# The MLP's down passes in another order, and the last pass's norm statistics between its products

## The chip, the cores and the metric

The kernel runs on one core of one Trainium2 chip. The metric is the device time of one execution in microseconds (us), the median of several runs; lower is better. TensorE, VectorE, ScalarE and GpSimd are PE, DVE, ACT and POOL in the rows, SyncE is SP.

## The reference, cut to what matters

The program computes two residual blocks over 1024 tokens of width 1024 and then a third one with attention. The change touches the MLP of the first two layers and the norms that follow it:

```python
for i in range(DEPTH):                       # DEPTH = 2
    ...
    x = x + g1[:, None, :] * y               # y: a pooling mixer in layer 0, a gated spatial mixer in layer 1
    h = modulate(rmsnorm(x, norm_mlp_g[i]), sh2, sc2)
    x = x + g2[:, None, :] * sq_relu_mlp(h, mlp_w1[i], mlp_w2[i])

def sq_relu_mlp(h, w1, w2):                  # w1 1024 x 4096, w2 4096 x 1024
    return jnp.square(jax.nn.relu(h @ w1)) @ w2
```

After layer 0 comes the rmsnorm and modulation of layer 1's mixer; after layer 1 come the final rmsnorm of the first model and, at once, the rmsnorm of the second (one joint norm in the kernel).

## The kernel before, in words

**Number format.** Every large product is made in three matmuls of split numbers: high part by high part, high by low, low by high (`product`, L2696 to L2698 in the rows). ACT copies the high part (`..._hi`), DVE subtracts it from the source for the low part (`..._lo`).

**Up phase.** `w1` is taken in 16 column chunks ("pairs" below). Two are made by `first_up`; then `fast` runs 14 times (`p` = 0 to 13) and makes one chunk of squared hidden values in 7 products instead of 8 (a Strassen-Winograd scheme: operands S1 to S4 are sums of blocks of the weight, T1 to T4 sums of blocks of the right side; products accumulate in banks A, B, C, D). `first_sums` makes T1, T3, T2, T4 of the first two chunks, on DVE, inside `fast` 0 and at the end of `fast` 4. `hidden_sum` makes them for the other chunks: on DVE for all but the last two (each is made one `fast` later), on POOL for those. All seven right sides of each chunk go to DRAM (`hidden`) and come back later as raw tiles.

**Down passes.** `passes` runs 18 times (`t` = 0 to 17). Pass `t` works on output block `o` = `PASSES[t][0]` (256 rows of the result) over the pairs `PASSES[t][1]` to `PASSES[t][2]`, so it has 7 products `q` of 2, 3 or 4 pairs each:

```python
PASSES = ((0, 0, 2), (1, 0, 3), (2, 0, 4), (3, 0, 4), (0, 2, 6), (1, 3, 7), (2, 4, 8), (3, 4, 8), (0, 6, 10),
          (1, 7, 11), (2, 8, 12), (3, 8, 12), (0, 10, 14), (1, 11, 14), (0, 14, 16), (2, 12, 16), (1, 14, 16),
          (3, 12, 16))
PRODUCTS = (("S1", "T1", "D", True), ("A11", "B11", "A", True), ("S2", "T2", "B", True), ("S3", "T3", "C", True),
            ("A12", "B21", "A", False), ("A22", "T4", "C", False), ("S4", "B22", "D", False))
```

Passes 0, 14 and 16 are the short ones. While TensorE makes product `q` of pass `t`, the others prepare pass `t + 1`, always in this order per `q`: DVE evicts the bank of product `q` (`evict`: into X with the gate, L2373, or into the running sum `UT`, L2367), then makes the low part of operand `q` of pass `t + 1` (`pass_lo`, L2290), then the low parts of raw tiles (`right_lower`, L2298). ACT makes the high parts in the same order (`pass_hi` L1620, `right_hi` L1626), and for the first pass of each output block it copies bank A to `UT` after product 1 (L1638). POOL makes the weight sums S1, S3, S2, S4 of pass `t + 1` (`pass_sums`, L1354). `S_sum` is one buffer for S1, S2 and S4, so S1 of a pass waits until all low parts of the pass before it are made (`ps_lo`). TensorE waits before product 4 of a block's first pass for the `UT` copy (`u_begun`), before product 5 for the eviction of product 3 (C1) and before product 6 for that of product 0 (D1).

Which raw tiles are prepared in which product is set by `right_steps(t)`: a table by hand, tile `q` of a new pair in product `q`, of a second new pair two products later. The list of `t` = -1 is the preparation inside the last `fast`; what is left of it (T4 and B22 of pair 1) comes first in pass 0.

**SyncE's queue** is also in an order by hand. In the last `fast` it loads the weights of pass 0 and 1, 8 raw tiles, stores the hidden sums, then reloads rows 0, 1 and 2 of X (512 KB each, L1042) and goes on to stores and raw tiles 12 and 13; pass 0 begins with the 1 MB of weights for pass 2 and raw tile 14, which is T1 of pair 2.

**The norm behind it.** In passes 16 and 17 ACT squares the finished 16 half-rows of X (`SQUARED`, `block_square`). In layer 0 POOL adds the first seven squares of each token half (`add_squares`, L1308) and TensorE sums over the partitions (`stat`, L2737), all behind the last product: for half 0 the sum and the eighth square, then for half 1. In layer 1 every square has its own `stat` (`both_stats`), ten of them between products and six behind the last. ACT takes the root (`deviation`), DVE the reciprocal (`invert`), TensorE spreads it over the columns of a bank (`spread`, L2767), and DVE and ACT make the normed tiles from it (L2161, L1543, L2169), on which the next stage's products wait.

## Time and profile before

| what | value |
| --- | --- |
| median of 3 runs | 2494.8 us (2494.01 to 2497.07) |
| the profiled execution's own time | 2492.86 us |
| its span in the profile | 2490.8 us |
| mean granted TensorE clock | 0.981 of full |
| PE busy | 2395.5 us, 96% of the span |
| DVE / ACT / POOL busy | 68% / 45% / 20% |
| PE's share of the chain that ended last | 85% |
| HBM traffic | 154 GB/s over the span |

The span is that of the profiled execution; its own time is 2.1 us longer, and the median of the runs is 1.9 us above that. A matmul's duration in the rows overlaps its neighbours', so what a stretch of matmuls takes is read from start to start.

### The profile page before, as it was taken

The page shows a single profiled execution, that of the slowest core. Times are in us where ns is not written, and L with a number is a line of the kernel's source. Part 1 is how long each engine was busy: PE and PEld are TensorE (multiplying, and loading weights), DVE is VectorE, ACT ScalarE, POOL GpSimd, SP SyncE. Part 2 cuts the span into 40 slices and gives each one's busy share as a digit, 9 for nine tenths or more (in the row PEclk, how much of TensorE's full clock was granted, in tenths as well). Part 3 has the DMA queues.
Part 4 walks back from the last instruction along what each step waited for, and adds up shares of the span by engine and source line. Part 5 has one row for each costly group of instructions (what it writes and reads, how often), then busy time and mean ns, then how long its engine had stood idle before and what let it go on. Part 6 is the DMA issues. An engine that isn't in the chain of part 4 may idle for free.

```text
span 2490.8 us, 32717 instructions
## 1 busy us (share of the span) xinstructions
PE 2395.5 (96%) x11232; PEld 1943.3 (78%) x11232; DVE 1699.9 (68%) x2706; ACT 1116.5 (45%) x1946; POOL 503.2 (20%) x439
## 2 busy tenths in 40 slices
PE   7999999899998999999999899999999999999998
PEld 2578888688877888887888688878788897886677
DVE  7787877787777555267866677785651226998873
ACT  2355445444433223245555543342321226887850
POOL 0200001333333000200000333331010003557731
PEclk9899999899998999999999899999999999999999
DMA  8716655755435730434543764441444472336521
GB/s 310 270 56 210 225 204 195 265 166 164 135 101 165 223 104 18 150 112 156 186 169 131 256 197 135 153 131 34 152 139 133 148 188 73 87 98 171 159 68 68
DMA packets 272393, 380.13 MB, mean 153 GB/s; under 512 B 63601, under 2 KB 173297, under 8 KB 272241
## 3 DMA queue, kind: packets, MB, share of 16 engines
q1 hardware_dynamic: 272240, 378.17, 47.0%
q8 instruction: 87, 1.43, 0.2%
q14 instruction: 66, 0.53, 0.1%
HBM read 277.44 MB, written 106.69 MB: 154 GB/s over the span
## 4 chain that ended last, share of the span: by engine, by line
PE 85%; DVE 5%; POOL 3%; issue 3%; ACT 2%; DMA 2%; SPq 0%; POOLq 0%; DVEq 0%; ACTq 0%
PE banks L2696 22%; PE banks L2698 22%; PE banks L2697 22%; PE banks L3254 2%; PE banks L3272 2%; PE banks L2781 2%; DMA stage<-hidden 1%; POOL probs L1419 1%; PE banks L3039 1%; PE banks L3041 1%; PE banks L3040 1%; PE banks L3241 1%; PE banks L3242 1%; PE banks L2845 1%; PE banks L2737 1%
## 5 line engine op out<-in xcount | busy, mean ns | idle before, releaser
L2696 PE MATMUL banks<-Hhi,Whi 128*128 128x512 f32 x1760 | 700.1, 398 | 41.6 <-ACT UT L1638 12.9
L2697 PE MATMUL banks<-Hlo,Whi 128*128 128x512 f32 x1760 | 691.1, 393 | 0.0
L2698 PE MATMUL banks<-Hhi,Wlo 128*128 128x512 f32 x1760 | 691.0, 393 | 0.0
L2696 PEld LDWEIGHTS banks<-Hhi,Whi 128*128 128x128 f32 x1760 | 334.3, 190 | 121.3 <-issue 42.9
L2698 PEld LDWEIGHTS banks<-Hhi,Wlo 128*128 128x128 f32 x1760 | 334.0, 190 | 71.1
L2697 PEld LDWEIGHTS banks<-Hlo,Whi 128*128 128x128 f32 x1760 | 334.4, 190 | 70.6 <-issue 2.4
L2696 PE MATMUL banks<-T,Whi 128*128 128x512 f32 x720 | 281.5, 391 | 0.0
L2698 PE MATMUL banks<-T,Wlo 128*128 128x512 f32 x720 | 280.7, 390 | 0.0
L2697 PE MATMUL banks<-T,Whi 128*128 128x512 f32 x720 | 280.6, 390 | 0.0
L2373 DVE SCALAR_TENSOR_TENSOR X<-banks,mod,X 128x512 f32<-128x512 f32 x180 | 134.3, 746 | 94.2 <-PE banks L2698 93.8
L1419 POOL TENSOR_SCALAR probs<-probs,rden 128x1024 f32<-128x1024 f32 (+2 forms) x128 | 118.7, 928 | 336.8 <-DVE rden L2639 327.4
L1620 ACT ACTIVATE Whi<-stage 128x512 fp32r<-128x512 f32 (+2 forms) x144 | 83.6, 582 | 170.0 <-PE banks L2698 165.4
L2698 PEld LDWEIGHTS banks<-T,Wlo 128*128 128x128 f32 x720 | 135.4, 188 | 28.4
L2697 PEld LDWEIGHTS banks<-T,Whi 128*128 128x128 f32 x720 | 135.5, 188 | 28.1
L2696 PEld LDWEIGHTS banks<-T,Whi 128*128 128x128 f32 x720 | 135.6, 188 | 27.8
L1364 POOL TENSOR_TENSOR slot<-slot,slot 128x512 f32<-128x512 f32 x16 | 22.2, 1385 | 635.2 <-ACT slot L1720 633.1
L1620 ACT ACTIVATE Whi<-S_sum 128x512 fp32r<-128x512 f32 (+2 forms) x108 | 63.1, 584 | 180.7 <-POOL S_sum L1354 94.0
L2644 DVE TENSOR_TENSOR PTl<-banks,PTh 128x512 fp32r<-128x512 f32 (+2 forms) x256 | 135.2, 566 | 6.2 <-ACT PTh L1917 5.4
L3254 PEld LDWEIGHTS banks<-const,probs 128*128 128x128 f32 x800 | 88.6, 140 | 56.6 <-DVE PTl L2644 22.5
L1917 ACT ACTIVATE PTh<-banks 128x512 fp32r<-128x512 f32 (+2 forms) x256 | 119.5, 504 | 28.3 <-PE banks L3254 25.7
L3254 PE MATMUL banks<-const,probs 128*128 128x128 f32 x800 | 117.1, 279 | 14.2 <-POOL probs L1419 8.5
L2004 DVE TENSOR_TENSOR Wlo<-stage,Whi 128x2048 fp32r<-128x2048 f32 x27 | 61.9, 2292 | 86.2 <-ACT Whi L1504 86.1
(259 smaller groups left out, 4196.4 us busy)
## 6 DMA issues: line engine op xcount, KB each, us to landing
stage<-w SPq DMA_DIRECT2D x58, 1024.0 KB, 6.9
stage<-hidden SPq DMA_DIRECT2D x224, 256.0 KB, 3.7
hidden<-slot SPq DMA_DIRECT2D x196, 256.0 KB, 2.1
stage<-ada_w SPq DMA_DIRECT2D x48, 1024.0 KB, 6.4
x_saved<-X SPq DMA_DIRECT2D x32, 512.0 KB, 4.1
stage<-w_in SPq DMA_DIRECT2D x13, 1024.0 KB, 6.3
X<-x_saved SPq DMA_DIRECT2D x24, 512.0 KB, 6.4
stage<-sgu_in SPq DMA_DIRECT2D x8, 1024.0 KB, 6.0
```

Of the source, the lines that this page charges most:

```text
L1419: nc.gpsimd.tensor_scalar(out=row, in0=row, scalar1=rden[:, u % 4:u % 4 + 1], scalar2=1.0, op0=ALU.mult, op1=ALU.mult).then_inc(probs_scal ...
L1620: nc.scalar.activation(pass_columns(t, operand_at(base, q)[0]), pass_source(T, t, q), ACT.Copy).then_inc(ps_hi, 1)
L1917: nc.scalar.activation(probs_t(PTh, u, kind, first, m), TP[:, g, 0:m * P] .rearrange("p (k q) -> p k q", q=P), ACT.Copy).then_inc(th_done, 1)
L2004: ins = nc.vector.tensor_tensor(Wlo[:, w % 2, at], stage[:, u % STAGES, at], Whi[:, w % 2, at].bitcast(F32), ALU.subtract)
L2373: nc.vector.scalar_tensor_tensor(out=x, in0=source, scalar=gate[:, k:k + 1], in1=x, op0=ALU.mult, op1=ALU.add).then_inc(evicted, 1)
L2644: nc.vector.tensor_tensor(probs_t(PTl, u, kind, first, m), TP[:, g, 0:m * P].rearrange("p (k q) -> p k q", q=P), probs_t(PTh, u, kind, fir ...
L2696: nc.tensor.matmul(out_bank, whi, xhi, start=start, stop=False, skip_group_check=onto)
L2697: nc.tensor.matmul(out_bank, whi, xlo, start=False, stop=False, skip_group_check=onto)
L2698: return nc.tensor.matmul(out_bank, wlo, xhi, start=False, stop=stop, skip_group_check=onto)
L2781: ins = nc.tensor.matmul(row_bank(cc, h), c_act[:, 2 * q + k:2 * q + k + 1], stage[:, u % STAGES, k * D + h * H:k * D + (h + 1) * H], star ...
L3254: ins = nc.tensor.transpose(TP[:, g, k * P:(k + 1) * P], PE_[:, u % 2, a:a + P], con("ident"))
L3272: ins = nc.tensor.matmul(OB[:, g % 2, :], VT[:, e, k, :], x[:, g % 2, k, :], start=k == tiles[0] and x is PTh, stop=k == tiles[-1] and x i ...
```

## The change

It has five parts, and both layers run all of them except where one is named.

1. `first_sums` moves from DVE to POOL, for both units, at the start of `fast` 0 and `fast` 4.
2. On POOL, S1 and S3 of pass `t + 2` are made right behind S4 of pass `t + 1`. For this S4 goes to a block of the weight tile (block 0, 0) and not to `S_sum`, and S1 waits for the third low part of the pass before, not for the seventh. The hidden sums of the last pair move from pass 0 to pass 1; those of the pair before it are interleaved with S1 to S4 of pass 0.
3. In pass 0, the raw tiles of pair 2 are prepared two products later than before, and the two leftover tiles of pair 1 behind operand 0 of pass 1. Rows 0 and 1 of X are reloaded in `fast` 7; in the last `fast`, raw tiles 12 and 13 are each loaded one store later. ACT waits in pass 2 for the store of T3 before it copies `UT`.
4. The last pass makes its products in the order 1, 2, 3, 4, 5, 0, 6, with evictions and squares to match.
5. The statistics of half 0, its root and its reciprocal come between products 0 and 6 of the last pass, and its `spread` right behind product 6. In layer 0, POOL adds six squares per half, not seven, and TensorE takes the last two as they are (3 `stat` a half). In layer 1, all but two of the 16 `stat` are made before the last product.

```diff
...
 SIDES = tuple(p[1] for p in PRODUCTS)
+LAST_ORDER = (1, 2, 3, 4, 5, 0, 6)
...
         for q in range(len(SIDES)):
-            steps[min(q + 2 * n, len(SIDES))].append((p, q))
+            steps[min(q + 2 * n + (2 if t == 0 else 0), len(SIDES))].append((p, q))
...
+def order_of(t):
+
+    return LAST_ORDER if t == NPASS - 1 else range(len(SIDES))
+
...
     now = [] if name == "A1" and t == FIRST_PASS[o] else [(t, name)]
-    short = t > 0 and t - 1 in LAST_PASS and PASSES[t - 1][2] - PASSES[t - 1][1] < 3
-    if short and 1 <= q < 4:
+    if t == NPASS - 1:
+        return now + {1: [(t - 1, "U21")], 2: [(t - 1, "U22")], 3: [(t - 1, "U12"), (t, "U21")], 5: [(t, "U22")],
+                      0: [(t, "U12")]}.get(q, [])
+    if t - 1 == LAST_PASS[0] and 1 <= q < 4:
         now.append((t - 1, ("U22", "U21", "U12")[q - 1]))
-    if t in LAST_PASS and PASSES[t][2] - PASSES[t][1] > 2 and q > 3:
+    if t == LAST_PASS[2] and q > 3:
         now.append((t, ("U22", "U21", "U12")[q - 4]))
...
-SQUARED = {}
+SQUARED = {2: {(NPASS - 1, 1): (4, 5, 6, 7), (NPASS - 1, 2): (8, 9), (NPASS - 1, 3): (10,), (NPASS - 1, 4): (11, 12),
+               (NPASS - 1, 5): (13,), (NPASS - 1, 0): (14,)},
+           4: {(NPASS - 1, 1): (0, 1, 2, 3), (NPASS - 1, 2): (4, 5, 6, 7), (NPASS - 1, 3): (8,),
+               (NPASS - 1, 4): (9, 10, 11, 12), (NPASS - 1, 5): (13,), (NPASS - 1, 0): (14,)}}
...
+                if p == PAIRS // 2:
                     sync.wait_ge(sums_lo, 16 * (l + 1))
                     for j in range(4):
                         sync.wait_ge(f_stored[1][j], 16 * (1 if j == 2 else 2) * (l + 1))
                     reload_row(0)
                     reload_row(1)
+                if last:
                     sync.wait_ge(mod_done, T("mod"))
                     reload_row(2)
                 store_block(p, g, 0)
+                store_block(p, g, 1)
                 if last:
                     load_raw(T, l, RAW + 4)
-                store_block(p, g, 1)
+                store_block(p, g, 2)
                 if last:
                     load_raw(T, l, RAW + 5)
-                store_block(p, g, 2)
 
...
-                            pool.wait_ge(ps_lo, 7 * n)
+                            pool.wait_ge(ps_lo, 7 * n - 4)
+                            pool.wait_ge(ps_sums, 4 * n)
...
-                        pool.wait_ge(ps_lo, 7 * n + 3)
-                        out, a, b, op = pass_columns(t, S_sum[:]), pass_block(T, t, 0, 1), pass_columns(t, S_sum[:]), ALU.subtract
+                        pool.wait_ge(ps_lo, 7 * n + 2)
+                        out, a, b, op = pass_block(T, t, 0, 0), pass_block(T, t, 0, 1), pass_columns(t, S_sum[:]), ALU.subtract
                     nc.gpsimd.tensor_tensor(out, a, b, op).then_inc(ps_sums, 1)
...
+                if p == 0:
+                    first_sums(T, l, 0)
+                if p == 4:
+                    first_sums(T, l, 1)
                 if last:
+                    pass_sums(T, l, 0, ("S1", "S3"))
                     hidden_sum(T.n["f"] - 1, 0)
                     hidden_sum(T.n["f"] - 1, 1)
-                    pass_sums(T, l, 0, ("S1", "S3"))
+                    pass_sums(T, l, 0, ("S2",))
                     hidden_sum(T.n["f"] - 1, 2)
+                    pass_sums(T, l, 0, ("S4",))
                     hidden_sum(T.n["f"] - 1, 3)
-                    pass_sums(T, l, 0, ("S2", "S4"))
+                    pass_sums(T, l, 1, ("S1", "S3"))
...
                 if t + 1 < NPASS:
-                    pass_sums(T, l, t + 1, ("S1", "S3", "S2"))
-                    for n in range(4 if t == 0 else 0):
-                        hidden_sum(g, n)
-                    pass_sums(T, l, t + 1, ("S4",))
+                    pass_sums(T, l, t + 1, ("S2", "S4"))
+                for n in range(4 if t == 1 else 0):
+                    hidden_sum(g, n)
+                if t + 2 < NPASS:
+                    pass_sums(T, l, t + 2, ("S1", "S3"))
...
-                if t == 0:
-                    for p, q in right_steps(-1)[len(SIDES)]:
-                        right_hi(T, l, p, q)
-                for q in range(len(SIDES)):
-                    act.wait_ge(pass_done, 7 * (NPASS * l + t) + q + 1)
+                for q in order_of(t):
+                    act.wait_ge(pass_done, done_by(l, t, q))
                     if q == 1 and t == FIRST_PASS[o]:
+                        if t == 2:
+                            act.wait_ge(t_stored["T3"], 16 * PAIRS * (l + 1))
                         nc.scalar.activation(UT[:, o, :], fast_bank("A", t), ACT.Copy).then_inc(u_begun, 1)
...
+                    if t == 0 and q == 0:
+                        for p, r in right_steps(-1)[len(SIDES)]:
+                            right_hi(T, l, p, r)
...
+                    if t == NPASS - 1 and q == 0:
+                        deviation(T, "blocks", 0, then == 4)
+                    for i in SQUARED[then].get((t, q), ()):
+                        block_square(T, l, i, then)
+                for p, r in steps[len(SIDES)]:
                     right_hi(T, l, p, r)
...
                         dve.wait_ge(w_hi, T("w", 1))
                         nc.vector.tensor_tensor(Wlo[:, T.n["w"] % 2, :], stage[:, T.n["u"] % STAGES, :],
                                                 Whi[:, T.n["w"] % 2, :].bitcast(F32), ALU.subtract).then_inc(unit_done, 1)
+                    if t == NPASS - 1 and q == 0:
+                        invert(T, 0, then == 4)
                 for p, r in steps[len(SIDES)]:
                     right_lower(T, l, p, r)
...
+            def block_stats(T, hf):
+
+                pe.wait_ge(sum_done, T("s", adds("blocks", 9 + 2 * hf)))
+                stat(T, hf, sums("blocks", hf), True, False, order="blocks")
+                for i in (12 + 2 * hf, 13 + 2 * hf):
+                    pe.wait_ge(sq_done, T("q", i + 1))
+                    stat(T, hf, sq_tile("blocks", i), False, i % 2 == 1, order="blocks")
+
...
-                        first_seven(T, order, hf)
-                        eighth(T, order, hf)
+                    block_stats(T, 1)
...
-                spread(T, 0, B7)
+                if order != "blocks":
+                    spread(T, 0, B7)
...
+                    if t == NPASS - 1 and q == 6:
+                        spread(T, 0, B7)
+                    if t == NPASS - 1 and then == 4 and q != 1:
+                        for i in SQUARED[then].get((t, LAST_ORDER[LAST_ORDER.index(q) - 1]), ()):
                             both_stats(T, i)
+                    if t == NPASS - 1 and then == 2 and q == 0:
+                        block_stats(T, 0)
 
...
```

**TensorE, last pass of layer 0 and what follows it.** Before, from the last matmul of product 6 on:

```order
L2698 MATMUL banks<-Hhi,Wlo 128x512
L2737 MATMUL banks<-ones,UT 128x1 x4
L2737 MATMUL banks<-ones,stage 128x1 x4
L2737 MATMUL banks<-ones,UT 128x1 x4
L2737 MATMUL banks<-ones,stage 128x1 x4
L2767 MATMUL banks<-const,rstd 128x128 x8
L3039 MATMUL banks<-Whi,Hhi 128x512
```

Now, from the last matmul of product 0 on (`T_77` is T1; L2721 to L2723 are product 6):

```order
L2723 MATMUL banks<-T_77,Wlo 128x512
L2762 MATMUL banks<-ones,UT 128x1 x4
L2762 MATMUL banks<-ones,stage 128x1 x8
L2721 MATMUL banks<-Hhi,Whi 128x512
...
L2723 MATMUL banks<-Hhi,Wlo 128x512
L2800 MATMUL banks<-const,rstd 128x128 x4
L2762 MATMUL banks<-ones,UT 128x1 x4
L2762 MATMUL banks<-ones,stage 128x1 x8
L2800 MATMUL banks<-const,rstd 128x128 x4
L3075 MATMUL banks<-Whi,Hhi 128x512
```

Three of the six `stat` and with them all of half 0's statistics stand ahead of product 6; the first half's spread stands ahead of the second half's statistics.

**ACT, pass 0 of layer 0.** Before (L1626 is a raw tile's high part, `T_77` that of tile 14; L1620 an operand of pass 1):

```order
L1626 ACTIVATE Hhi<-stage 128x512 x2
L1620 ACTIVATE Whi<-S_sum 128x384
L1626 ACTIVATE T_77<-stage 128x512
L1638 ACTIVATE UT<-banks 128x512
L1620 ACTIVATE Whi<-stage 128x384
```

Now:

```order
L1658 ACTIVATE Whi<-S_sum 128x384
L1664 ACTIVATE Hhi<-stage 128x512 x2
L1675 ACTIVATE UT<-banks 128x512
L1658 ACTIVATE Whi<-stage 128x384
L1658 ACTIVATE Whi<-S_sum 128x384
L1664 ACTIVATE T_77<-stage 128x512
```

The copy to `UT` stands ahead of tile 14 and two operands ahead of it too; the two leftover tiles of pair 1 still stand before the copy.

**DVE, `fast` 0 of layer 0.** Before (`first_90` are the sums of chunk 0, `U_89` and `U_88` the joins of bank B and C):

```order
L2256 TENSOR_TENSOR S_sum<-S_sum,stage 128x512
L2228 TENSOR_TENSOR first_90<-first_90 128x512 x2
L2235 TENSOR_TENSOR Wlo<-stage,Whi 128x512
L2273 TENSOR_TENSOR U_89<-banks,U_88 128x512
L2228 TENSOR_TENSOR first_90<-first_90 128x512 x2
L2235 TENSOR_TENSOR Wlo<-S_sum,Whi 128x512
L2256 TENSOR_TENSOR S_sum<-stage,S_sum 128x512
L2273 TENSOR_TENSOR U_88<-banks,U_89 128x512
```

Now:

```order
L2285 TENSOR_TENSOR S_sum<-S_sum,stage 128x512
L2264 TENSOR_TENSOR Wlo<-stage,Whi 128x512
L2302 TENSOR_TENSOR U_89<-banks,U_88 128x512
L2264 TENSOR_TENSOR Wlo<-S_sum,Whi 128x512
L2285 TENSOR_TENSOR S_sum<-stage,S_sum 128x512
L2302 TENSOR_TENSOR U_88<-banks,U_89 128x512
```

The four sums ahead of the second join are gone from DVE.

## Rows read from the trace of the kernel before

**Rows 1.** The page, first line.
```profile
span 2490.8 us, 32717 instructions
```

**Rows 2.** PE's waits over the whole span: who waited for whom, us in total, times, longest.
```profile
PE banks L2696 <- ACT UT L1638: 12.9, 2, 7.1
PE banks L2696 <- DVE X L2373: 12.3, 7, 3.5
...
PE banks L2696 <- DVE U L2273: 7.3, 3, 3.1
```

**Rows 3.** PE timeline, pass 0, layer 0: start, us, instruction, [idle before it <- releaser].
```profile
454.25 0.77 PE L2696 MATMUL banks<-Hhi,Whi 128*128 128x512 f32 x1 [5.81 <-ACT UT L1638]
454.81 0.63 PE L2697 MATMUL banks<-Hlo,Whi 128*128 128x512 f32 x1
455.24 0.63 PE L2698 MATMUL banks<-Hhi,Wlo 128*128 128x512 f32 x1
...
460.66 0.77 PE L2696 MATMUL banks<-Hhi,Whi 128*128 128x512 f32 x1 [3.51 <-DVE X L2373]
```

**Rows 4.** Busy time by stretch: PE, PEld, DVE, ACT, POOL, then PEclk, DMA share, GB/s.
```profile
454.00:460.00 6.00, 2.90 (x6) 1.82 (x6) 5.80 (x7) 3.94 (x9) 4.76 (x4) 0.50 1.04 410
```

**Rows 5.** The chain that ended last, pass 0, layer 0: start, us, what.
```profile
445.03 7.94 DMA stage<-hidden
```

**Rows 6.** ACT timeline, pass 0, layer 0.
```profile
452.99 0.63 ACT L1626 ACTIVATE T<-stage 128x512 fp32r<-128x512 f32 x1 [2.97 <-DMA stage<-hidden]
453.52 0.58 ACT L1638 ACTIVATE UT<-banks 128x512 f32<-128x512 f32 x1
```

**Rows 7.** DVE's waits from 444.3 to 475.7 us (passes 0 and 1, layer 0).
```profile
DVE Hlo L2298 <- ACT Hhi L1626: 2.5, 2, 1.9
DVE T L2298 <- ACT T L1626: 2.2, 1, 2.2
```

**Rows 8.** Single lines of the program: ns min/median/max, first and last start.
```profile
L2298 DVE TENSOR_TENSOR T<-stage,T x96: 675/680/1787, 429.2 to 1663.5; 128x512 fp32r<-128x512 f32 x96
```
```profile
L2367 DVE TENSOR_TENSOR UT<-banks,UT x64: 676/691/693, 457.5 to 1725.5; 128x512 f32<-128x512 f32 x64
```
```profile
L1364 POOL TENSOR_TENSOR slot<-slot,slot x16: 1267/1348/1563, 424.3 to 1422.2; 128x512 f32<-128x512 f32 x16
```

**Rows 9.** DVE timeline, fast 0, layer 0.
```profile
176.03 1.48 DVE L2228 TENSOR_TENSOR first<-first 128x512 f32<-128x512 f32 x2
...
178.62 1.51 DVE L2228 TENSOR_TENSOR first<-first 128x512 f32<-128x512 f32 x2
...
181.45 0.69 DVE L2273 TENSOR_TENSOR U<-banks,U 128x512 f32<-128x512 f32 x1
```

**Rows 10.** PE timeline, fast 0, layer 0.
```profile
182.28 0.51 PE L2696 MATMUL banks<-Hhi,Whi 128*128 128x512 f32 x1 [3.06 <-DVE U L2273]
```

**Rows 11.** DVE timeline, pass 14, layer 0.
```profile
708.23 1.15 DVE L2290 TENSOR_TENSOR Wlo<-S_sum,Whi 128x512 fp32r<-128x512 f32 x1 [1.26 <-ACT Whi L1620]
```

**Rows 12.** PE timeline, pass 14, layer 0, and pass 16, layer 1.
```profile
713.30 0.47 PE L2696 MATMUL banks<-Hhi,Whi 128*128 128x512 f32 x1 [1.55 <-DVE X L2373]
```
```profile
1704.02 1.08 PE L2737 MATMUL banks<-g_sq,stage 128*128 128x2 f32 x8 [1.93 <-ACT stage L1523]
```

**Rows 13.** PE timeline from the end of layer 0's last pass.
```profile
765.95 0.39 PE L2697 MATMUL banks<-Hlo,Whi 128*128 128x512 f32 x1
766.18 0.39 PE L2698 MATMUL banks<-Hhi,Wlo 128*128 128x512 f32 x1
771.56 1.87 PE L2737 MATMUL banks<-ones,UT 128*128 128x1 f32 x8 [4.99 <-POOL UT L1308]
...
783.77 0.77 PE L3039 MATMUL banks<-Whi,Hhi 128*128 128x512 f32 x1
```

**Rows 14.** PE timeline from the end of layer 1's last pass.
```profile
1740.88 5.68 PE L2737 MATMUL banks<-g_sq,stage 128*128 128x2 f32 x48
```
```profile
1752.12 0.76 PE L2696 MATMUL banks<-Hhi,Whi 128*128 128x512 f32 x1 [3.65 <-DVE Hlo L2169]
```

97 lines of the change are left out of this document (43 added, 54 removed).

## Prediction, made before the changed kernel ran

> **What bounds the kernel now.** I read the page first: the span is 2490.8 us [rows 1] and TensorE is busy for 96% of it, so only what makes TensorE wait, or run at a lower clock, is worth anything. Then who waits for whom [rows 2]. In the stages that the change touches TensorE waits 12.9 us for ACT's copies to `UT` (two waits, the longer 7.1), 12.3 us for DVE's evictions into X (seven waits, the longest 3.5) and 7.3 us for DVE's joins (three, the longest 3.1). The same waits in order of time show what they cost. Matmuls start every 0.23 us while TensorE runs on [first two rows of rows 13]. Before product 4 of pass 0 TensorE stands for 5.81 us, and the matmuls after it start 0.43 us apart (454.81 to 455.24); three products' waits later it stands for 3.51 us again [rows 3]. The granted clock of that stretch is 0.50, the 1.2 GHz level of the two [rows 4]. So a wait costs itself and 0.2 us for each matmul that follows at the low level: here 5.8 + 6 × 0.2 for product 4 and 3.5 + 12 × 0.2 for the next two, 12.9 us in layer 0, and as much or a little more in layer 1, whose first wait is 7.1.
>
> Why it waits there is in the chain and on ACT's timeline. The chain rests for 7.94 us on one transfer of a raw tile, until 452.97 [rows 5]. ACT then handles that tile (its gap of 2.97 us ended by the DMA), and the `UT` copy stands behind it in ACT's queue [rows 6]. The DMA queues carry 410 GB/s there with a share of 1.04 [rows 4], so the tile is late because everything is: 1.5 MB of X rows and 1 MB of weights were queued ahead of it.
>
> **The change part by part.** The profiled execution took 2492.9 us, 1.9 below the median of the runs; the sum is made against 2492.9.
>
> (a) *First sums to POOL.* DVE spends 1.48 and 1.51 us on the four sums ahead of the join that TensorE waits for [rows 9]; TensorE's wait is 3.06 us [rows 10]. Without them the join comes 3.0 us earlier and 0.1 of the wait stays. With 8 slow matmuls after it (0.2 each, as in rows 3) that is 3.0 + 1.5 = 4.5; I take 4.3 a layer, both layers have it: **8.6**. Bounds: 6 (POOL's sums are late for the next users) and 9.5 (all of it). The four sums cost POOL about 1.35 us each, the price of the same shape [rows 8]; POOL does nothing else there.
>
> (b) *Passes 0 and 1.* The `UT` copy no longer stands behind tile 14 (two products earlier in the queue), only behind tiles 12 and 13. Two X rows of 512 KB fewer are queued ahead, at 410 GB/s [rows 4] 2.6 us, which brings tile 13 to within about a microsecond of the copy's due time and tile 14 to about 450.4. The 5.8 us wait goes. Next late is DVE: tile 14 is now in DVE's order ahead of the eviction C1 that product 5 waits for, so product 5 starts near 452.5 and not at 449.6: a wait of 2 to 3 us stays, perhaps with slow matmuls. After it the limit is DVE's own work. It was idle 2.5 + 2.2 us for raw tiles between 444.3 and 475.7 [rows 7], and about 2 more in small gaps; of its work, the operations with two SBUF inputs took 1.1 us longer when a POOL operation ran (675 against 1787 ns, while those with a PSUM input stay at 676 to 693) [rows 8], and two of the four hidden sums that did this leave the stretch ahead of the critical eviction: 2.2 us. So DVE can be 4.7 + 2 + 2.2 - 0.7 (the rest of the tile's wait) = 8.2 us earlier, below the 12.9 that TensorE lost. I take 8.3 a layer, **16.6**. Bounds: 8 (half of it, if the tiles come no earlier) and 26 (all). The hidden sums are finished later now, in pass 1, and X row 5 with them: DVE may wait some 3 us for it in pass 2, where it has over 1 us to spare in each product of 2.7 us and nobody waits for it before product 5. I cost that, and the new wait of ACT for the store of T3, at nothing: cover gone, it is up to 3 us a layer.
>
> (c) *S1 and S3 two passes ahead.* In the short passes DVE stands 1.26 us for an operand whose source POOL has only begun [rows 11], and TensorE then 1.55 us for the eviction behind it [rows 12]. X has 12.3 - 2 × 3.5 = 5.3 us of such waits left [rows 2], and pass 16 of layer 1 shows 1.93 us on a square [rows 12], followed by a low clock for six matmuls. Six slow matmuls are 1.2. 5.3 + 1.9 + 1.2 = **8.4**. Bounds 5 and 10 (each restart also costs a little, which I leave out).
>
> (d) *End of layer 0.* From the last matmul (766.18 + 0.23) to the first of the values (783.77) are 17.4 us [rows 13]: 5.0 us are the wait for POOL's last squares, four `stat` at some 1.8 us (the first has 1.87) are 7.2, and 5.2 remain for two spreads and a root and reciprocal. Now three `stat` stand before product 6; I price each at 0.9 (48 rows in 5.68 us in layer 1 make 0.95 for the 8 rows of one [rows 14]), together 2.8. They also cover the eviction D1, which product 6 now waits for at once (0.75 us). Behind the product stand the same 5.2 and three `stat`, 8.0 at most; the old rows ran after an idle stretch, at the low level, and if the spreads halve as the `stat` do, 6.6, which I take. 17.4 - 2.8 - 6.6 = **8.0**. Bounds 5 and 9.5.
>
> (e) *End of layer 1.* From 1740.88 to 1752.12 are 11.2 us [rows 14]. Four of the six `stat` (3.6 us) go in front of the last product, where TensorE still pays for them. Behind it stay one spread (from the end of the 48 rows at 1746.56 to the wait's start at 1752.12 - 3.65 = 1748.47 it was 1.9; half of it at the full clock), two `stat` of 0.9, and part of the 3.65 us of wait, since the first normed tiles are made beside the `stat`: 0.9 + 1.8 + 2.4 = 5.1. 11.2 - 3.6 - 5.1 = **2.5**. Bounds 0 and 4.
>
> The sum is 8.6 + 16.6 + 8.4 + 8.0 + 2.5 = 44.1 us: 2492.9 - 44.1 = 2448.8 for such an execution, 2450.7 or **2451** for the median.
>
> One point against part (a) is seen in rows 8: DVE operations with both inputs in SBUF stretch by 1.1 us beside POOL. The Trainium skill (page "SBUF — State Buffer", section "Who interferes with whom") says the same as a rule: a VectorE instruction with two SBUF inputs and a GpSimd one that reads SBUF exclude each other for a whole instruction. By that rule alone the four sums would block DVE for up to 4 × 1.3 us where they freed 3.0, and (a) would be a loss of 2 us a layer. The sum keeps the gain, since in POOL's queue nothing stands before them, their squares are those of the first chunks, made before `fast` 0, and the operations they may block then are others than the join.
>
> **The rivals.**
> *The tiles stay late* (chance 0.20). Rows 4 and 5 speak for it: the DMA queues are full, 1 MB of weights still goes ahead of tile 14, and raw tile 13 is even issued one store later. Then (b) gives only half, 8 us, and some of (c) is taken by later waits: a gain of 25 to 34, 2461 to 2470.
> *Everything goes* (0.12). The low clock never comes back in pass 0, and the waits of (a) to (e) vanish up to their upper bounds: a gain of 54 to 59, 2436 to 2441.
> *DVE is overloaded, slower* (0.04). S1 and S3 used to run while DVE was standing; two passes ahead they run beside DVE's work with two SBUF inputs. That is 2 operations in each of 17 passes and 2 layers, 68 in all; at 1.1 us each [rows 8] 75 us of DVE time. If all of it came on the path, 75 - 45 = 30 us slower: 2525. It decides once DVE's work for a product passes TensorE's 2.7 us; against it, the number of POOL operations in a pass is as before, and in the long passes TensorE has no wait in rows 2 today, so DVE keeps up there.
> *It does not do what it says* (0.02): the waits move one product on and cost the same, 2490 to 2495. Against it: five separate places would all have to fail.
>
> **How the numbers follow.** The forecast, 2442 to 2460, has 0.62. For eight times in ten I add the near part of both neighbours: 2438 to 2468. Faster by more than 0.2% (5 us, about what this kernel's measurement can tell from no change) are the forecast, the late tiles and the full gain: 0.94; within 0.2%: 0.02; slower: 0.04.
>
> **What would show it.** (a) right: no TensorE wait on a join of about 3 us in `fast` 0 in either layer, and POOL operations on `first` ending before the second join. (b) right: the wait for `UT` is below 1 us, product 5 of pass 0 waits 2 to 3 us for an eviction into X, pass 2 starts about 8 us earlier relative to pass 0. Wrong if tile 14 lands as late as before relative to the start of pass 0, or if TensorE waits in pass 1 or 2, for DVE behind X row 5. (c) right: no wait of over 0.5 us in passes 14 to 16. (d) right: under 10 us from the last matmul to the first of the values, and no TensorE wait over 0.5 us before product 6. (e) right: some 7 to 8 us in place of 11.2, with 16 of the narrow rows (two `stat`) behind the last product. The forecast is wrong as a whole if the up phase or the long passes, which have no waits now, show new ones.

## The result, and the profile after

The changed kernel takes 2474.4 us (median of 4 runs, 2473.96 to 2477.19) against 2495.9 for the kernel before in the same session (2494.01 to 2497.07). The ratio is 0.9917 (95% interval 0.9900 to 0.9934): 21 us faster, where 44 were forecast. The time lies above the forecast of 2442 to 2460, and above the wider range of eight times in ten, which ended at 2468. The span of the profiled execution is 2472.0 us, 18.8 below [rows 1].

The table is the ledger of that difference. A stage is measured from the start of its first matmul to the start of the next stage's first one, in PE's timeline; the last one ends at the first matmul of the values (layer 0) or of the heads (layer 1).

| stage | layer 0: before, after, difference | layer 1: before, after, difference | forecast, both layers |
| --- | --- | --- | --- |
| `fast` 0 (a) | 23.98, 21.77, -2.2 | 23.95, 19.55, -4.4 | -8.6 |
| `fast` 3 | 19.06, 21.73, **+2.7** | 19.04, 23.35, **+4.3** | none |
| last `fast` | 19.18, 19.55, +0.4 | 20.43, 24.37, **+3.9** | none |
| pass 0 (b) | 23.07, 16.09, -7.0 | 23.23, 15.13, -8.1 | -16.6 with pass 1 |
| pass 1 (b) | 14.79, 15.97, +1.2 | 15.05, 15.90, +0.9 | |
| pass 14 (c) | 11.72, 10.70, -1.0 | 11.71, 10.71, -1.0 | -8.4 with pass 16 |
| pass 16 (c), 17 and end (d, e) | 48.59, 39.86, -8.7 | 52.91, 54.76, **+1.9** | -8.0 (d), -2.5 (e) |

Together -17.3; the other 1.5 us are spread over stages that the change leaves alone. All other passes agree to 0.01 us. So nearly every forecast gain came, smaller, and `fast` 3, the last `fast` and layer 1's last passes lost 13.1 us that the forecast did not have.

The expected texts below call the second stage `fast` 4, because POOL's program has the first sums of unit 1 at the start of its `fast` 4. Counted in TensorE's matmuls the stage that grew is `fast` 3 (`p` = 3, from 224.47 to 246.20 us in layer 0); `fast` 4 takes 20.74 us in all four cases. How that comes about is told at POOL's rows.

PE's waits over the whole span after the change (us in total, times, longest), to be read beside [rows 2]:

```profile
PE banks L2721 <- DVE X L2397: 14.5, 8, 4.0
PE banks L2721 <- DVE U L2302: 9.7, 5, 3.4
...
PE banks L2800 <- DVE rstd L2081: 2.9, 3, 1.6
...
PE banks L2721 <- ACT UT L1675: 0.5, 1, 0.5
```

The 12.9 us for `UT` are 0.5 now, as forecast. But the joins (`U`) went up, 7.3 to 9.7, although (a) took two waits of 3.1 out of them, and the evictions into X went up, 12.3 to 14.5. PE's timeline tells where (start, us, instruction, idle before it and releaser). First the places that answer to [rows 3, 10, 12, 13, 14]:

```profile
180.83 0.47 PE L2721 MATMUL banks<-Hhi,Whi 128*128 128x512 f32 x1 [1.23 <-DVE U L2302]
...
240.64 0.47 PE L2721 MATMUL banks<-Hhi,Whi 128*128 128x512 f32 x1 [2.41 <-DVE U L2302]
...
448.65 0.47 PE L2721 MATMUL banks<-Hhi,Whi 128*128 128x512 f32 x1 [0.54 <-ACT UT L1675]
...
454.26 0.77 PE L2721 MATMUL banks<-Hhi,Whi 128*128 128x512 f32 x1 [3.98 <-DVE X L2397]
...
470.39 0.47 PE L2721 MATMUL banks<-Hhi,Whi 128*128 128x512 f32 x1 [1.41 <-DVE X L2397]
...
706.17 0.47 PE L2721 MATMUL banks<-Hhi,Whi 128*128 128x512 f32 x1 [0.91 <-DVE X L2397]
...
736.09 0.47 PE L2721 MATMUL banks<-Hhi,Whi 128*128 128x512 f32 x1 [1.09 <-DVE X L2397]
...
766.58 1.13 PE L2800 MATMUL banks<-const,rstd 128*128 128x128 f32 x8 [0.71 <-DVE rstd L2081]
...
1388.05 0.47 PE L2721 MATMUL banks<-Hhi,Whi 128*128 128x512 f32 x1 [3.44 <-DVE U L2302]
...
1734.48 0.77 PE L2721 MATMUL banks<-Hhi,Whi 128*128 128x512 f32 x1 [2.78 <-DVE Hlo L2210]
```

The wait at 240.64 is new (`fast` 3; the same 2.41 us stand at 1190.46 in layer 1), and the one at 1388.05 was 1.1 us before. Both name a join of DVE. What made DVE late is in its own timeline of `fast` 3:

```profile
233.93 2.60 DVE L2312 TENSOR_TENSOR slot<-slot,slot 128x512 f32<-128x512 f32 x2
236.45 1.77 DVE L2264 TENSOR_TENSOR Wlo<-S_sum,Whi 128x512 fp32r<-128x512 f32 x1
238.33 1.57 DVE L2285 TENSOR_TENSOR S_sum<-stage,S_sum 128x512 f32<-128x512 f32 x1
239.82 0.68 DVE L2302 TENSOR_TENSOR U<-banks,U 128x512 f32<-128x512 f32 x1
```

and in POOL's, which makes the first sums of unit 1 there:

```profile
234.69 2.99 POOL L1393 TENSOR_TENSOR first<-first 128x512 f32<-128x512 f32 x2 [66.23 <-ACT first L1728]
237.85 1.50 POOL L1393 TENSOR_TENSOR first<-first 128x512 f32<-128x512 f32 x1 [0.17 <-POOL first L1393]
```

Three DVE operations with both inputs in SBUF, 0.68 us each when alone, took 1.6 to 1.9 (one of the two in the first row, and the next two). The join with a bank as input took 0.68 as ever. Together 3.1 us, of which TensorE saw 2.4. This is the stretch of [rows 8] in a place in which nobody waited before: there DVE made these four sums from 267.10 us on, behind its last join of `fast` 4.

POOL made them 32 us earlier, in `fast` 3. It had nothing to do for 66.23 us and stood at the sums already, so not their place in its program but what they wait for set the time: the last square of unit 1, which ACT makes in `fast` 3 (L1728). From there on they run beside the operations that make the joins of `fast` 3. The rule of the Trainium skill that the prediction set aside (page "SBUF — State Buffer", section "Who interferes with whom": a VectorE instruction with two SBUF inputs and a GpSimd one that reads SBUF exclude each other) is what these rows show.

The loss in layer 1's last pass looks different. Here PE does not wait at all (three places of its timeline):

```profile
1703.93 4.23 PE L2762 MATMUL banks<-g_sq,stage 128*128 128x2 f32 x32
1708.03 0.77 PE L2721 MATMUL banks<-Hhi,Whi 128*128 128x512 f32 x1
1708.60 0.63 PE L2722 MATMUL banks<-Hlo,Whi 128*128 128x512 f32 x1
1709.03 0.63 PE L2723 MATMUL banks<-Hhi,Wlo 128*128 128x512 f32 x1
...
1712.87 0.63 PE L2723 MATMUL banks<-Hhi,Wlo 128*128 128x512 f32 x1
```

The twelve matmuls of a product start 0.43 us apart where 0.23 is usual. Busy time by stretch (PE, PEld, DVE, ACT, POOL, then the granted clock, DMA share, GB/s) gives the reason; the first row is 32 narrow matmuls, the next ones are the products behind such pieces:

```profile
1696.00:1699.40 3.40, 3.40 (x33) 3.38 (x31) 1.45 (x2) 2.19 (x4) 0.00 (x0) 1.00 0.00 0
1699.40:1703.90 4.50, 4.50 (x15) 3.58 (x15) 0.00 (x0) 0.00 (x0) 0.00 (x0) 0.62 0.00 0
...
1707.90:1713.20 5.30, 5.30 (x14) 4.24 (x14) 0.00 (x0) 0.00 (x0) 0.00 (x0) 0.50 0.01 3
1720.60:1725.00 4.40, 4.40 (x15) 3.51 (x15) 0.00 (x0) 0.00 (x0) 0.00 (x0) 0.63 0.00 0
```

PE is busy for the whole of each stretch, and the clock still falls to the 1.2 GHz level (0.50) behind a piece of 32 `stat` matmuls of two columns each. (0.62 and 0.63 are stretches that were at this level for most of their time.) In the kernel before no more than 16 stood in one piece ahead of a product, and the pass kept its clock:

```profile
1709.00:1736.00 27.00, 27.00 (x143) 23.02 (x143) 12.50 (x19) 8.58 (x13) 1.28 (x1) 1.00 0.01 1
1736.00:1741.00 5.00, 5.00 (x33) 4.39 (x32) 3.53 (x3) 1.15 (x2) 0.00 (x0) 1.00 0.00 0
```

### The profile page after: what moved, and what is told of

It reads as the page before. It is cut to its first block, busy times and chain, and to the rows that moved or that the text cites. A ratio compares the mean times of both kernels' runs of the same rounds, so it can differ in the third digit from the quotient of the medians.

```text
span 2472.0 us, 32746 instructions
## 1 busy us (share of the span) xinstructions
PE 2393.0 (97%) x11248; PEld 1943.4 (79%) x11248; DVE 1712.7 (69%) x2690; ACT 1117.1 (45%) x1946; POOL 521.4 (21%) x453
## 4 chain that ended last, share of the span: by engine, by line
PE 86%; DVE 6%; issue 3%; POOL 2%; ACT 1%; DMA 1%; SPq 0%; DVEq 0%; POOLq 0%; ACTq 0%
PE banks L2721 22%; PE banks L2723 22%; PE banks L2722 22%; PE banks L3290 2%; PE banks L3308 2%; PE banks L2814 2%; PE banks L3075 1%; PE banks L3076 1%; PE banks L3077 1%; PE banks L3277 1%; PE banks L2762 1%; PE banks L3278 1%; PE banks L2876 1%; POOL probs L1456 1%; DMA stage<-hidden 1%
## 5 line engine op out<-in xcount | busy, mean ns | idle before, releaser
L2721 PE MATMUL banks<-Hhi,Whi 128*128 128x512 f32 x1760 | 700.0, 398 | 33.3 <-DVE X L2397 14.5
L2723 PE MATMUL banks<-Hhi,Wlo 128*128 128x512 f32 x1760 | 691.0, 393 | 0.0
L2721 PEld LDWEIGHTS banks<-Hhi,Whi 128*128 128x128 f32 x1760 | 334.3, 190 | 112.5 <-issue 32.2
L2723 PEld LDWEIGHTS banks<-Hhi,Wlo 128*128 128x128 f32 x1760 | 333.8, 190 | 70.8
L2721 PE MATMUL banks<-T,Whi 128*128 128x512 f32 x720 | 282.1, 392 | 0.0
L2723 PE MATMUL banks<-T,Wlo 128*128 128x512 f32 x720 | 281.4, 391 | 0.0
L1658 ACT ACTIVATE Whi<-stage 128x512 fp32r<-128x512 f32 (+2 forms) x180 | 105.0, 583 | 225.9 <-PE banks L2723 225.9
L2723 PEld LDWEIGHTS banks<-T,Wlo 128*128 128x128 f32 x720 | 135.8, 189 | 28.5
L2721 PEld LDWEIGHTS banks<-T,Whi 128*128 128x128 f32 x720 | 136.0, 189 | 28.1
L2319 DVE TENSOR_TENSOR Wlo<-stage,Whi 128x512 fp32r<-128x512 f32 (+2 forms) x180 | 135.9, 755 | 4.9 <-ACT Whi L1658 4.3
L1372 POOL TENSOR_TENSOR S_sum<-stage 128x512 f32<-128x512 f32 (+2 forms) x36 | 48.3, 1341 | 421.5 <-DMA stage<-w 397.4
```

Of the source, the lines that this page charges most:

```text
L1658: nc.scalar.activation(pass_columns(t, operand_at(base, q, t)[0]), pass_source(T, t, q), ACT.Copy).then_inc(ps_hi, 1)
L2319: nc.vector.tensor_tensor(pass_columns(t, lo), pass_source(T, t, q), pass_columns(t, hi).bitcast(F32), ALU.subtract).then_inc(ps_lo, 1)
L2721: nc.tensor.matmul(out_bank, whi, xhi, start=start, stop=False, skip_group_check=onto)
L2723: return nc.tensor.matmul(out_bank, wlo, xhi, start=False, stop=stop, skip_group_check=onto)
```

## The experiments

Each has 4 runs beside the kernel before, and a profile; ratios are to the kernel before, and differences of stages are between the profiled executions, against the changed kernel's. How far a stage varies is read from the kernels that don't differ in it: 0.05 us where TensorE has no wait, up to 1.7 where it has one (the clock behind the wait comes and goes), 2 in layer 1's last `fast`, and from -3.2 to +1.6 in layer 1's last pass and end. Stages that aren't named stayed within that.

### Do POOL's sums block DVE? (`fast` 3 and `fast` 0)

**e1_unit1_dve.** In POOL's `fast` the two lines of `p == 4` go; in DVE's they come back behind the last step:

```diff
                 after(6)
+                if p == 4:
+                    first_sums(T, l, 1, SUMS_MADE)
```

> The changed kernel, with the four first sums of unit 1 back on DVE, behind the last operation of fast 4, as in the kernel before; unit 0's stay on POOL. Theory (POOL and DVE exclude each other): the changed kernel's new wait of TensorE in fast 4, 2.41 us in either layer, comes from three DVE operations with both inputs in SBUF that took 1.6 to 1.8 us in place of 0.68 while POOL made these sums. Then the wait goes in both layers, fast 4 takes 19.04 us in both (21.7 and 23.4 in the changed kernel), and the time is 2474.4 - 7.0 = 2467.4. Rival (the wait is due to the raw weights or stores of that stage, which the change also moved): it stays, 2474.

Measured: 2470.0 us (2467.4 to 2470.9), ratio 0.9902 (0.9886 to 0.9919). `fast` 3 takes 19.04 us in both layers, 2.7 and 4.3 less, and has no wait. DVE's timeline there, in which the same three kinds of operation are short again:

```profile
234.39 1.51 DVE L2323 TENSOR_TENSOR slot<-slot,slot 128x512 f32<-128x512 f32 x2
235.81 0.68 DVE L2275 TENSOR_TENSOR Wlo<-S_sum,Whi 128x512 fp32r<-128x512 f32 x1
236.60 0.69 DVE L2296 TENSOR_TENSOR S_sum<-stage,S_sum 128x512 f32<-128x512 f32 x1
237.21 0.68 DVE L2313 TENSOR_TENSOR U<-banks,U 128x512 f32<-128x512 f32 x1
```

The exclusion theory holds to 0.1 us in the stage. The whole time fell by 4.4 between the medians and not by 7; the two ratios' intervals overlap, and in the profiled execution the last passes of both layers, which the edit leaves alone, took 2.1 us more.

**e5_gap.** As e1, and unit 0's sums on DVE too, but in a place in which it stood: ahead of operand 4 of the first weight.

```diff
             def ops(T, base, qs):
+                if qs[0] == 4:
+                    first_sums(T, g // PAIRS, 0, SUMS_MADE)
                 for q in qs:
```

> The changed kernel, with all first sums on DVE: unit 1's behind fast 4 as in the kernel before, unit 0's ahead of operand 4's weight, where DVE stands for 2.76 us in layer 0 (from 162.7) and 5.4 us in layer 1. Theory (exclusion; DVE needs 0.6 to 0.7 us for a sum alone, POOL takes 1.3 and up to 1.1 of DVE's time with each that meets a DVE operation with both inputs in SBUF): the four sums fit into the gap, TensorE's waits of 0.94 and 1.23 us in fast 0 of layer 0 go (DVE's 1.82 and 1.78 us operations there are back at 0.68), fast 0 takes 19.1 to 19.6 us in both layers (21.8 and 19.55 in the changed kernel), and fast 4 takes 19.04: 2474.4 - 7.0 - 2.4 = 2465.0. Rival (the first tiles' stores are not done when DVE comes to the sums, DVE waits and the operands 4 to 6 come late): fast 0 as long as in the changed kernel or up to 2 us longer, 2467 to 2471.

Measured: 2466.3 us (2465.0 to 2468.5), ratio 0.9888 (0.9871 to 0.9904). In the changed kernel DVE's operations of that place were

```profile
165.48 1.82 DVE L2264 TENSOR_TENSOR Wlo<-stage,Whi 128x512 fp32r<-128x512 f32 x1 [2.76 <-ACT Whi L1737]
167.23 2.38 DVE L2245 TENSOR_TENSOR X<-X 128x512 f32<-128x512 f32 x2
```

and with the sums in the gap

```profile
163.31 3.13 DVE L2266 TENSOR_TENSOR first<-first 128x512 f32<-128x512 f32 x4
166.36 0.69 DVE L2273 TENSOR_TENSOR Wlo<-stage,Whi 128x512 fp32r<-128x512 f32 x1
166.96 1.29 DVE L2241 TENSOR_TENSOR X<-X 128x512 f32<-128x512 f32 x2
```

Two stretched operations (1.82 and some 1.78) are gone, `fast` 0 of layer 0 takes 19.8 us in place of 21.77, and layer 1's, where POOL's sums met nothing, stays at 19.5. So in layer 0 these 2 us of (a)'s gain were eaten by the same exclusion, in operations ahead of the join and not in the join. (A wait of 0.45 us for a join stays in e5.)

### Does the clock fall behind narrow rows? (last pass)

**e2_narrow_spread.** The same `stat` matmuls in pieces of 8 or 16, some between the four chunks of a product:

```diff
+                        if t == NPASS - 1 and then == 4 and p == p0 + 1:
+                            for i in {3: (2, 3), 4: (6, 7), 0: (11, 12)}.get(q, ()):
+                                both_stats(T, i)
...
-                        for i in SQUARED[then].get((t, LAST_ORDER[LAST_ORDER.index(q) - 1]), ()):
+                        for i in {2: (0, 1), 3: (4, 5), 4: (8,), 5: (9, 10), 0: (13,), 6: (14,)}[q]:
```

and in layer 0 one `stat` behind the first chunk of the sixth product made, one behind its third, one behind it.

> The changed kernel, with TensorE's narrow rows (the stat groups) in the last pass spread: in layer 1 no more than 16 rows in one piece where there were three pieces of 32, some of them between the four chunks of a product, and in layer 0 eight, eight and eight in and behind the sixth product in place of 24 behind it. The same rows are computed. Theory (the clock falls behind a long piece of narrow rows): the products behind the pieces of 32 rows start a matmul every 0.37 to 0.44 us for 12 matmuls, where 0.23 to 0.24 is usual, 5.2 us in layer 1 and 1.6 in layer 0; the kernel before had at most 16 rows in a piece and 0.24 behind them. Spread, the products run at 0.24: 2474.4 - 6.8 = 2467.6. Rival A (it is the share of narrow rows in the pass and not the length of a piece): the clock is as low, no change within 1 us. Rival B (a stat in the middle of a product stands in front of its square and waits): a new wait of 1 to 3 us in the last pass takes part of it back, 2469 to 2471.

Measured: 2469.0 us (2466.0 to 2470.0), ratio 0.9900 (0.9883 to 0.9916). Layer 1's last pass and end are 6.3 us shorter (37.6 for 43.9), and 6.3 in each of the four later kernels with this edit; the eleven without it lie between 40.7 and 45.5. Layer 0's are 0.8 shorter, which is within what the others show. Busy time by stretch, the same products and the same narrow rows:

```profile
1696.00:1700.90 4.90, 4.90 (x40) 4.61 (x38) 1.45 (x2) 2.19 (x4) 0.00 (x0) 1.00 0.00 0
1700.90:1707.20 6.30, 6.30 (x46) 5.79 (x45) 2.25 (x3) 2.44 (x2) 0.00 (x0) 1.00 0.00 0
1707.20:1712.30 5.10, 5.10 (x28) 4.37 (x28) 2.95 (x2) 2.19 (x4) 0.00 (x0) 1.00 0.02 3
```

The clock stays at the upper level (2.4 GHz) through pieces of 16. Rival A falls: the number of narrow rows in these products is the same, only the pieces are shorter. Rival B's wait did not come. In layer 0 the expected 1.6 us could not be shown.

All the profiles together say how sure the effect is. The twelve without this edit (the changed kernel and eleven runs) have three pieces of 32 each, and behind 32 of these 36 the next product was at the low level for most of its twelve matmuls; behind the other four it kept the clock (two in e4, one each in e12 and e16). Behind the piece of 24 in layer 0 the clock fell in seven of the twelve (in the changed kernel it was 0.62 from 757.8 to 762.3) and held in five. In the five with this edit it fell once, behind a piece of 8 in layer 0 of e18 (0.63), and never in layer 1's last pass until TensorE waits behind its last product. So short pieces make the fall rare, they don't rule it out.

### What shortened passes 14 and 16?

**e8_one_ahead.** POOL makes S1 and S3 one pass ahead again:

```diff
-                    pass_sums(T, l, t + 1, ("S2", "S4"))
+                    pass_sums(T, l, t + 1, ("S1", "S3", "S2", "S4"))
...
-                if t + 2 < NPASS:
-                    pass_sums(T, l, t + 2, ("S1", "S3"))
```

> The changed kernel, with POOL making S1 and S3 one pass ahead again, S2 and S4 behind them in the same pass, as before the change (S4 still goes into the block of A11, hidden sums stay in pass 1). Theory (my term c, now sized by the two traces: 1.0 us in pass 14, 1.3 in pass 16 of layer 0 and 1.0 in pass 14 of layer 1): the waits in passes 14 and 16 are 1.5 and 1.5 to 2 us again in place of 0.9 and 1.1, 3.5 to 4.5 us over both layers, 2478 to 2479. Rival (POOL's operations two passes ahead only moved where they meet DVE, and passes 14 and 16 gained by the other parts of the change, the evictions' order): 2474, no difference over 1 us.

Measured: 2476.7 us (2470.1 to 2479.4), ratio 0.9928 (0.9904 to 0.9952). PE's waits in passes 14 and 16 of layer 0 did not move, 0.91 and 1.10:

```profile
707.16 0.47 PE L2718 MATMUL banks<-Hhi,Whi 128*128 128x512 f32 x1 [0.91 <-DVE X L2394]
...
737.09 0.47 PE L2718 MATMUL banks<-Hhi,Whi 128*128 128x512 f32 x1 [1.10 <-DVE X L2394]
```

My theory of (c) falls for these passes. (In layer 1 the last `fast`, which has two sums fewer in this run, is 2.3 us shorter and pass 0 2.4 longer.) What the edit leaves in is that S4's operand no longer lies in `S_sum`, so S1 of the next pass need not wait for the last low part.

**e11_s_sum_late.** e8, and those waits as before:

```diff
-                            pool.wait_ge(ps_lo, 7 * n - 4)
+                            pool.wait_ge(ps_lo, 7 * n)
...
-                        pool.wait_ge(ps_lo, 7 * n + 2)
+                        pool.wait_ge(ps_lo, 7 * n + 3)
```

> The run e8_one_ahead (S1 and S3 one pass ahead, which left the waits of passes 14 and 16 at 0.91 and 1.09 us), and on top of it POOL's waits for the buffer of the sums as in the kernel before: S1 waits for all seven splits of the pass before it in place of three, S4 for three in place of two. Nothing else differs. Theory (term c's gain did not come from S1 and S3 being two passes ahead but from S4's operand leaving the buffer of the sums, which lets POOL begin S1 four splits earlier): the waits of passes 14 and 16 are 1.5 us again, passes 14 take 11.7 us (10.7) in both layers and pass 16 of layer 0 12.2 (10.86): 3.3 us slower than e8_one_ahead, profiled span 2476.5. Rival (the order of evictions in the short passes was the cause): no difference over 0.5 us, 2473.

Measured: 2480.0 us (2479.6 to 2482.7), ratio 0.9949 (0.9933 to 0.9966).

```profile
710.82 0.47 PE L2718 MATMUL banks<-Hhi,Whi 128*128 128x512 f32 x1 [1.55 <-DVE X L2394]
...
738.85 0.47 PE L2718 MATMUL banks<-Hhi,Whi 128*128 128x512 f32 x1 [0.57 <-DVE UT L2388]
742.01 0.47 PE L2718 MATMUL banks<-Hhi,Whi 128*128 128x512 f32 x1 [1.55 <-DVE X L2394]
```

These are the waits of [rows 12] to 0.01 us. Pass 14 is 1.0 us longer and pass 16 1.3 in both layers, all that (c) brought there. The cause is that POOL need not wait so long for the buffer, not the distance; the rival, the order of the evictions, is the changed kernel's here too and falls.

### The last `fast` and passes 0 and 1

Here one number is given per layer: the sum of last `fast`, pass 0 and pass 1, since what one loses another can give back. Before it was 57.0 and 58.7 us, in the changed kernel 51.6 and 55.4. The three runs above that change nothing from there on (e1, e2, e5) show 0.2 to 1.4 more in layer 0 and -0.2 to 1.2 in layer 1, so less than about 1.4 us says nothing.

**e3_hidden_first.** POOL's order in the last `fast` as before: hidden sums 0 and 1, then S1 and S3, hidden sums 2 and 3, S2 and S4.

> The changed kernel, with POOL's order in the last fast as before: hidden sums 0 and 1 first, then S1 and S3, hidden sums 2 and 3, S2 and S4 (and behind them S1 and S3 of pass 1, as in the changed kernel). Theory (exclusion): the changed kernel's wait of 3.44 us for a join in the last fast of layer 1 is there because POOL waits for the weights with the four hidden sums queued behind, and these then meet DVE's splits of raw tiles (five operations of 1.5 to 1.8 us for 0.68). With hidden sums 0 and 1 in the time in which DVE stands, layer 1's last fast takes 20.4 us again (24.4) and layer 0's 19.1 (19.45); pass 0 keeps its gain: 2474.4 - 4.3 = 2470.1. Rival (the new order is what brought the tiles of pass 0 early, since the stores of hidden sums go in front of raw loads): pass 0 loses 2 to 5 us a layer, 2474 to 2480.

Measured: 2472.9 us (2471.9 to 2474.8), ratio 0.9917 (0.9901 to 0.9934). The last `fast` of layer 1 is 3.6 us shorter, its pass 0 2.9 longer (UT wait 1.96). The cause of the loss in the last `fast` is the order, since it goes with it: in the changed kernel POOL waits until 1375.70 for weights with the hidden sums behind them, and these then meet DVE's splits of raw tiles (POOL's timeline, then DVE's):

```profile
1375.70 0.73 POOL L1372 TENSOR_TENSOR S_sum<-stage 128x256 f32<-128x256 f32 x1 [184.86 <-DMA stage<-w]
...
1381.26 1.48 POOL L1382 TENSOR_TENSOR slot<-slot,slot 128x512 f32<-128x512 f32 x1
```

```profile
1381.51 1.78 DVE L2327 TENSOR_TENSOR Hlo<-stage,Hhi 128x512 fp32r<-128x512 f32 x1
1383.21 0.68 DVE L2302 TENSOR_TENSOR U<-banks,U 128x512 f32<-128x512 f32 x1
1383.81 0.41 DVE L2319 TENSOR_TENSOR Wlo<-S_sum,Whi 128x256 fp32r<-128x256 f32 x1
1384.14 3.16 DVE L2327 TENSOR_TENSOR T<-stage,T 128x512 fp32r<-128x512 f32 x2
```

But the sum over the three stages is only 0.8 us better: what the last `fast` gains, pass 0 waits for its raw tiles.

**e4_no_delay.** The raw tiles of pass 0 split two products earlier, as before the change.

```diff
-            steps[min(q + 2 * n + (2 if t == 0 else 0), len(SIDES))].append((p, q))
+            steps[min(q + 2 * n, len(SIDES))].append((p, q))
```

> The changed kernel, with the splits of pass 0's raw tiles not put off by two products. Theory (the order of ACT's queue was the cause of the wait for UT): the copy to UT stands behind tile 14 again, which lands at 452 us in layer 0, 9 us after the pass begins; TensorE's wait for UT comes back at some 3 to 5 us (the tile is 1 us earlier than in the kernel before) and the wait for C1 shrinks from 4.0 to 1 or 2: 3 to 5 us slower over both layers, 2478 to 2480. Rival (the gain of pass 0 came from fewer bytes and hidden sums ahead): no difference over 1 us, 2474. Second rival (all of the gain of pass 0 hangs on the order): 15 us slower, 2489.

Measured: 2480.3 us (2479.5 to 2481.3), ratio 0.9947 (0.9931 to 0.9964). The wait for `UT` is back (5.36 us at 454.44, the C1 wait 1.31), the sum is 57.8 and 57.6 us, 6.2 and 2.2 more. In layer 1 the wait for `UT` is 3.10 us. The theory's size was right (2478 to 2480), and so was its mechanism; what it did not have is a wait of 3.05 us in pass 1 of layer 0.

**e6_hidden_dve.** The hidden sums of the last `fast` on DVE, which stands at its start, in place of POOL.

```diff
+                else:
+                    for n in range(4):
+                        hidden_sum(g - 1, n)
                 after(0)
```

> The changed kernel, with the four hidden sums of the pair before the last made by DVE at the start of the last fast, where it stands 3.2 us in layer 0 and 4.6 in layer 1 for the first weights of pass 0, in place of POOL's among its pass sums. Theory (exclusion): DVE makes them in 2.6 us while it stood, its splits of raw tiles stay at 0.68 us, the joins come on time: layer 1's last fast takes 19.1 to 20 us (24.4), layer 0's 19.1 (19.45). In pass 0 the raw tile that lands last (6.4 us in its queue) still rules, as the run with POOL's hidden sums first showed (it gained 3.6 us in the last fast of layer 1 and lost 2.9 in pass 0): pass 0 gives 3 us back in layer 1. Together 2474.4 - 0.4 - 4.6 + 3 = 2472.4. Rival A (the earlier stores of the sums bring the raw tiles forward): pass 0 keeps its length, 2469. Rival B (the sums' weights of the pass wait behind them on DVE): a join wait of 1 to 2 us in the last fast of either layer, 2473 to 2476.

Measured: 2470.2 us (2467.6 to 2470.7), ratio 0.9901 (0.9884 to 0.9918). The last `fast` of layer 1 is 3.5 us shorter (20.9, a little above the expected 19.1 to 20), pass 0 1.8 and 1.9 longer; the sum 52.8 and 53.7. In layer 1 that is near what was expected; in layer 0 nothing is won. Of the 4.2 us between the medians these stages explain 0.5: `fast` 3 of layer 1 and layer 0's last pass were 1.6 and 1.5 shorter by their own variation.

**e7_row2.** X row 2 reloaded behind row 3 in pass 0, in place of in the last `fast`.

> The changed kernel, with X row 2 (512 KB) reloaded behind row 3 in pass 0 in place of ahead of the last blocks' stores in the last fast; so 512 KB fewer are queued ahead of raw tiles 12 and 13. Theory (the raw tile that lands 9.3 us after the start of pass 0 sets the waits of 3.98 and 3.75 us for C1, and it is late because of the bytes ahead of it): at the 400 GB/s of that stretch it lands 1.3 us earlier, and the wait shrinks to 2.7 in both layers: 2474.4 - 2.6 = 2471.8. Rival (DVE's own work sets the wait): 2474, the wait stays within 0.3 us. Second rival (row 2 is late now): a wait of 1 to 4 us in pass 1 for an eviction into X, 2476 to 2482.

Measured: 2476.4 us (2474.6 to 2477.6), ratio 0.9927 (0.9911 to 0.9944). The wait for C1 is 2.91 us in layer 0 and 3.76, unmoved, in layer 1, and pass 1 of layer 0 takes 2.8 us more, with a wait of 2.63 us for an eviction into X, as the second rival has it, but DVE shows no wait for row 2 there: POOL's sum S2 takes 2.88 us there and DVE stands 1.31 us for it, as in e12 below. So bytes ahead in the last `fast` are not what holds tile 14 in layer 1, and at most 1.1 us of it in layer 0. SyncE's timeline of the changed kernel has a candidate:

```profile
444.33 0.38 SPq L1082 DMA_DIRECT2D stage<-hidden  x1
444.76 0.44 SPq L1091 DMA_DIRECT2D stage<-w  x1
445.46 4.37 SPq L1082 DMA_DIRECT2D stage<-hidden  x8
```

Tile 14 is the first of the eight. Its 256 KB are issued right behind 1 MB of weights for pass 2.

**e12_tile_first.** Tile 14 ahead of those weights.

> The changed kernel, with raw tile 14 issued ahead of the weights of pass 2 (1 MB) in the sync engine's queue, where it was issued 0.7 us behind them. Nothing else moves. Theory (the tile takes 6.4 to 6.6 us to land, against some 3 for the tiles around, because it queues behind that 1 MB; it is issued at 445.5, since its buffer comes free only then, so that X row 2, which is issued earlier, does not matter): it lands at 448.5 to 449.5 in place of 452.0, the waits for C1 in pass 0 (3.98 and 3.75 us) shrink to 1 us or less, 3 us and some slow matmuls in either layer: 2474.4 - 7 = 2467.5. Rival A (DVE's work ahead of C1 takes its place): the wait shrinks to 2 us, 2470. Rival B (the weights of pass 2 are late instead, POOL's S1 and S3 of pass 2 meet DVE in pass 1): pass 1 gives 2 to 3 us back a layer, 2472 to 2474.

Measured: 2475.3 us (2472.8 to 2478.7), ratio 0.9924 (0.9908 to 0.9941). In layer 0 tile 14 is issued 3.0 us after the start of pass 0 in both kernels; it landed 3.9 us later and not 6.6. ACT takes it without a wait, the wait for C1 is 2.5 and 2.4 us (forecast: 1 or less), pass 0 is 1.6 and 1.8 us shorter, and pass 1 is 3.3 and 3.4 longer. The time is a little above rival B's, and not by its mechanism: POOL's S1 and S3 of pass 2 are made behind a wait of 1.03 us for the weights and meet nobody. In pass 1 DVE now waits for the high part of S2, whose sum took POOL 2.88 us (1.67 in the changed kernel), beside four DVE operations with two SBUF inputs (POOL's and DVE's timelines):

```profile
464.96 2.88 POOL L1374 TENSOR_TENSOR S_sum<-S_sum,stage 128x512 f32<-128x512 f32 x1 [8.28 <-DVE Wlo L2321]
```

```profile
468.59 1.16 DVE L2321 TENSOR_TENSOR Wlo<-S_sum,Whi 128x512 fp32r<-128x512 f32 x1 [1.31 <-ACT Whi L1660]
```

**e16_hidden_pass0.** POOL's hidden sums of the last pair back in pass 0, between S2 and S4.

> The changed kernel, with POOL's four hidden sums of the last pair back in pass 0, between S2 and S4 of pass 1, as before the change; DVE's and ACT's orders as in the changed kernel. Theory (exclusion): up to four of them meet DVE ahead of C1 of pass 0, whose wait grows from 3.98 by 2 us or more, and pass 1's wait of 1.41 goes: pass 0 18 to 20 us (16.09 and 15.13), pass 1 14.8 (15.97 and 15.90), 2 to 5 us slower in all, 2476 to 2479. Rival (they run in the time in which DVE stands for tile 14 and cost nothing there): pass 0 as long as now and pass 1 1.2 us shorter, 2472.

Measured: 2476.2 us (2475.1 to 2476.8), ratio 0.9923 (0.9906 to 0.9940). The sum is 56.0 and 57.5, 4.4 and 2.0 more. Pass 0 grew by 1.7 and 1.6, a little less than expected, and pass 1 did not shrink but grew as well, by 2.2 and 0.6. Moving them to pass 1 was worth 2 to 4 us a layer.

**e15_hidden_last_dve.** These four made by DVE, spread over passes 0 and 1.

> The changed kernel, with the four hidden sums of the last pair made by DVE (one behind the last step of pass 0, one behind the first of pass 1, two behind its fifth and sixth) in place of by POOL in pass 1. Theory (exclusion bounds passes 0 and 1): each of these sums costs DVE 1.1 us when POOL makes it and 0.6 when DVE does, and ahead of the eviction C1 of pass 1, where TensorE waits 1.41 us, stand two of either; the wait falls to 0.3, pass 1 takes 14.5 us in both layers (15.97 and 15.90), pass 0 stays: 2474.4 - 2.8 = 2471.6. Rival (DVE is the bound by its number of operations): four more on DVE lengthen the wait by 1 to 2 us, 2476 to 2478.

Measured: 2478.6 us (2476.4 to 2483.1), ratio 0.9929 (0.9912 to 0.9946). The wait before C1 of pass 1 is 1.57, not 0.3, pass 0 is 2.0 and 1.9 us longer, and the sum is 53.9 and 55.7. My theory falls in this form: taking the sums off POOL does not shorten pass 1.

### All that helped, together

**e13_best_a** is e5 + e2 + e12, **e14_best_b** has e6 besides.

> The changed kernel with three edits that were run alone and the one beside it: all first sums on DVE, unit 0's in its gap (e5_gap: 9.0 us less in fast 0 and 4), the narrow rows of the last passes spread (e2_narrow_spread: 6.3 in layer 1, 0.7 in layer 0), and raw tile 14 ahead of the weights of pass 2 (e12_tile_first, expected 7). If they add up: 2474.4 - 9 - 7 - 7 = 2451.5. If the raw tiles still rule pass 0 and take back what the last fast gains: 2456 to 2459.

> As e13_best_a, and the hidden sums of the pair before the last on DVE in its idle time (e6_hidden_dve: 3.5 us less in the last fast of layer 1, 0.4 in layer 0, 1.9 us given back in pass 0 of either layer because the raw tile did not land earlier). Theory (with tile 14 ahead of the weights nothing holds pass 0 to its old time): the 3.9 us are kept, 2447.6. Rival (the splits of raw tiles on DVE are the bound of pass 0 then): half of it is given back, 2450 to 2452.

Measured: 2463.6 us (2461.4 to 2465.3), ratio 0.9883 (0.9866 to 0.9899), and 2460.2 us (2458.6 to 2463.0), ratio 0.9865 (0.9848 to 0.9881). The parts outside of passes 0 and 1 add up to 0.1 us in the stages (`fast` 0 and 3, last pass); e12's part is missing, since pass 1 gives it back. Both are some 12 us slower than if everything had added up, and above their rivals too (2456 to 2459, and 2450 to 2452).

**e17_best_c** is e5 + e2 + e6 + e15, **e18_best_d** has e12 besides.

> All edits that DVE and the clock call for, without tile 14 first: first sums on DVE (unit 0's in its gap), hidden sums on DVE (the last pair's too), narrow rows spread. If they add up as measured alone: fast 0 and 4 -9.0, last fast -3.9, last passes -7.4, pass 0 +3.8 (e6), pass 1 -2.8 (if e15's theory holds): 2474.4 - 19.3 = 2455.1.

> As e17_best_c, with raw tile 14 ahead of the weights of pass 2. By e12 it gives pass 0 1.4 to 1.8 us a layer and took 3.1 to 3.4 back in pass 1, where POOL's sums met DVE. If the exclusion was what took it back, most of the gain stays now: 2452 to 2454. If not: 2458.

Measured: **2459.5 us** (2458.0 to 2459.7), ratio 0.9854 (0.9837 to 0.9870), and 2460.9 us (2457.9 to 2462.9), ratio 0.9857 (0.9841 to 0.9873). Both beat the two kernels of the study, e17 the changed one by some 15 us. Tile 14 first (e12) is of no use here either: in the profiled executions the three stages sum to 0.8 and 3.1 us more with it.

## Why the prediction was wrong

**Outside all parts: `fast` 3 and the last `fast`, 11.3 us lost.** This is the step that failed. Part (a) priced moving the first sums where they left DVE's path (`fast` 0) and said of POOL's side that "the operations they may block then are others than the join". True, and no comfort: DVE works in order, so any blocked operation ahead of a join delays it. Unit 1's sums, which stood behind all joins of `fast` 4 and cost nobody anything, were not priced in their new place at all. The prediction had their squares "made before `fast` 0", which holds for unit 0 alone; those of unit 1 are made in `fast` 0 to 3, and the idle POOL took up the sums in the middle of `fast` 3. Unpriced too were the hidden sums in the last `fast`, which the change moved behind a wait for weights. The prediction's own sign came true here, that new waits in the up phase make the forecast wrong as a whole. Run e1 shows 7.0 us for the first (2.7 and 4.3), e3 and e6 3.5 to 3.6 for the second in layer 1 (22.1 to 24.7 us in the kernels that keep POOL's order there, 20.3 to 20.9 in the five that don't). The text had the price (1.1 us an operation, [rows 8]) and the wrong rival for it: it looked for an overload in the passes, where there was none (all long passes agree to 0.01 us). Over `fast` 0 and `fast` 3 together, moving the first sums to POOL gained 6.6 us and lost 7.0. So the loss that the prediction set aside was nearer to the truth than its gain of 8.6, by way of a stage that neither had.

**(a)** 6.6 of 8.6. Layer 1 gave the forecast 4.4. Layer 0 lost 2 us to two DVE operations that POOL's sums stretched, shown by e5.

**(b)** 13.1 of 16.6. The `UT` wait went as said (0.54 us), product 5 waits 3.98 and not 2 to 3, and pass 1 has a wait of 1.41. Shown: the order of the splits is worth 6.2 and 2.2 us (e4), the place of the hidden sums 4.4 and 2.0 (e16). What the earlier reload of X rows 0 and 1 is worth, no run shows. The tile's time was mis-sized: forecast to be there at 450.4, it landed at 452.1. The 1 MB of weights issued 0.7 us ahead of it is the larger part of what holds it (e12: 6.6 to 3.9 us from issue to landing), which the forecast knew of and did not price. The step "cover gone, up to 3 us a layer" was about the right size for pass 1 (1.2 and 0.9), in another place. The tile earlier (e12), the hidden sums off POOL (e15) and fewer bytes (e7) each moved a wait within passes 0 and 1 and none shortened their sum. One thing recurs: in each layer's pass 1 in which POOL's S2 of pass 2 took 2.9 to 3.5 us (e12, e15 and e16 in both layers, e4 and e7 in layer 0), DVE then stood 1.3 us for it and the pass took 16.2 to 19.3 us; in the other runs' layers S2 took 1.7, as in the changed kernel, and the pass 15.2 to 16.0 (e11 apart, where it took 16.4 and 18.0; the combined kernels go with the first group, up to 21.5). That DVE, freed of one wait, holds off POOL's S2 and pays with the next is likely the reason; no run changes it alone, so it stays open.

**(c)** About 3.3 in passes 14 and 16 (without layer 1's pass 16) where some 5 were forecast there, and for a reason that I had not named: the forecast's S1 and S3 two passes ahead bring nothing (e8), the freed buffer brings all of it (e11). The check "no wait over 0.5 us" failed: 0.91 and 1.09 remain. Of the 5.3 us of waits that it took from [rows 2], 0.7 stood in pass 1 and not in these passes.

**(d)** 7.4 of 8.0. The mechanism and nearly the size were right: from the end of the last product at 762.25 to the first of the values at 767.89 are 5.6 us, where 6.6 were summed. But the product behind the 24 narrow matmuls took 4.4 us in place of 2.8 (757.81 to 762.25), which the sum did not have. No run takes this part apart, so which of its moves brought how much is argued from the rows alone.

**(e), and layer 1's share of (c):** 5.6 us forecast, 1.9 lost. The place of the 16 narrow matmuls and the wait behind the last product (2.78 us against 3.65) came as said. The failed step is "four of the six `stat` go in front of the last product, where TensorE still pays for them": it priced the narrow rows at their own time and not the clock that they leave to the products behind. In pieces of 32 they cost 6.3 us more than in pieces of 16 (e2); with that back, these passes gain 4.4, near the 5.6.

What failed, summed: 11.3 (sums not priced) + 6.3 (clock) + 2.0 (a) + 3.5 (b) + 0.6 (d) + 1.9 (c) + 1.2 (e) = 26.8 us, the difference between 44.1 and the ledger's 17.3.

## What to carry to other kernels

A sum moved from DVE to POOL is not free for DVE: look at each DVE operation with both inputs in SBUF that will run beside it, and ask whether a join stands behind them in DVE's queue; a gap in DVE's own timeline is often the better place (e5: four sums in 3.1 us, no cost). An operation given to an idle engine runs as soon as what it waits for is there, which can be a stage ahead of its place in the program (here `fast` 3 in place of `fast` 4): ask for that moment, and what runs beside it then. Narrow matmuls between wide ones should stand in short pieces, since TensorE can be busy without a break, as the profile shows it, and still lose its clock for the product behind. And when a change moves an operand to another buffer, ask who was waiting for the old one before crediting the new order.

## What the runs showed of the hardware that was not expected

TensorE's granted clock fell to the 1.2 GHz level while it was busy for 100% of the time: behind 32 of 36 pieces of 32 matmuls of two columns and 7 of 12 pieces of 24 with one column; behind the pieces of 16 and 8 in the five kernels that have only these ahead of the last product it fell once (e18, 0.63). The Trainium skill (page "TensorE: Matmul & The Clock Gate", section "Why this matters for your kernels") warns of idle gaps between bursts; here the profile shows no gap at all.

The exclusion works on POOL too: its sum of 128 x 512 takes 1.3 us alone and took 2.88 beside four DVE operations with two SBUF inputs, which kept their 0.68 (e12).

The cost of the same wait varies: the 2.41 us of `fast` 3 in layer 1 made the stage 23.35 us in the changed kernel and 21.7 in three other kernels that do not differ there (e6, e11, e16), 1.6 us that come and go with the clock behind the wait (0.74 granted in the 6.6 us behind it in the changed kernel, 1.00 in e6).
